# Reordering the last down-projection column groups of a hybrid decoder layer on eight cores

**Trace summary.** One profiled execution on the slowest core, in us unless ns is written; L12 is line 12 of the kernel. 1 busy time (PEld: TensorE's weight loads), 2 busy tenths in 40 slices (PEclk: granted clock), 3 DMA queues, 4 the chain that ended last, 5 costly groups with the idle time before them and its releaser, 6 DMA issues.

```text
span 2688.7 us, 39171 instructions; the slowest of 8 cores (2646.4 to 2688.7 us)
## 1 busy us (share of the span) xinstructions
PE 2568.1 (96%) x13552; PEld 1269.0 (47%) x13552; DVE 1676.4 (62%) x2135; ACT 828.6 (31%) x1633; POOL 388.6 (14%) x348
## 2 busy tenths in 40 slices
PE   6999999999999999999998999899999999999988
PEld 3445674444444444444443677344444444444433
DVE  3643544676856866856457444566776676676648
ACT  3334645332204204204203554423402502501500
POOL 2100000000330330330100000000051051051000
PEclk9999999999999999999999999999999999999999
DMA  9773446636486486486668555753677467467452
GB/s 148 120 126 67 81 79 141 153 64 126 86 170 106 82 174 105 82 174 105 134 119 177 79 84 97 151 130 63 123 126 149 86 123 151 87 121 149 91 126 110
DMA packets 92430, 313.34 MB, mean 117 GB/s; under 512 B 34768, under 2 KB 53840, under 8 KB 60880
## 3 DMA queue, kind: packets, MB, share of 16 engines
q0 software_dynamic: 52992, 236.50, 52.5%
q1 hardware_dynamic: 39248, 74.34, 8.9%
HBM read 467.08 MB, written 23.07 MB: 182 GB/s over the span
## 4 chain that ended last, share of the span: by engine, by line
PE 82%; DVE 6%; DMA 5%; issue 3%; ACT 2%; POOL 1%; DVEq 0%; ACTq 0%; POOLq 0%; SPq 0%
PE psum L427 27%; PE psum L675 26%; PE psum L740 16%; PE psum L769 7%; DVE racc L1053 2%; PE psum L492 2%; DMA wring<-w_down 2%; DMA xreg<-w_down 1%; ACT racc L800 1%; DVE racc L1056 1%; DMA y<-racc 1%; POOL spare L1534 1%; DMA wring<-wring 1%; DVE rext L1053 1%; DMA rexu<-w_gate 1%
## 5 line engine op out<-in xcount | busy, mean ns | idle before, releaser
L1053 DVE TENSOR_TENSOR racc<-racc,psum 128x1024 f32<-128x1024 f32 (+1 forms) x368 | 375.5, 1053 | 258.2 <-PE psum L740 110.0
L427 PE MATMUL psum<-xreg,wring 128*128 128x512 bf16 x1792 | 404.0, 383 | 15.3 <-ACT racc L800 11.1
L427 PE MATMUL psum<-wring,xreg 128*128 128x256 bf16 (+1 forms) x2592 | 350.4, 294 | 1.9 <-DVE rexu L1056 1.9
L427 PEld LDWEIGHTS psum<-wring,xreg 128*128 128x128 bf16 x2592 | 250.4, 98 | 93.3 <-issue 15.1
L427 PEld LDWEIGHTS psum<-xreg,wring 128*128 128x128 bf16 x1792 | 174.5, 99 | 224.1 <-issue 30.1
L1004 ACT COPY misc<-psum 128x512 f32<-128x512 f32 x58 | 34.0, 586 | 640.9 <-PE psum L675 633.8
L675 PE MATMUL psum<-xreg,spare 128*128 128x512 bf16 x928 | 219.2, 379 | 0.0
L740 PE MATMUL psum<-spare,xreg 128*128 128x512 bf16 x768 | 183.9, 401 | 28.2 <-DVE racc L1053 19.1
L675 PE MATMUL psum<-xreg,wring 128*128 128x512 bf16 x928 | 209.8, 379 | 0.0
L1053 DVE TENSOR_TENSOR spare<-wring 128x1024 bf16<-128x1024 bf16 (+1 forms) x186 | 162.4, 877 | 67.7 <-DMA wring<-w_down 54.7
L740 PE MATMUL psum<-wring,xreg 128*128 128x512 bf16 x768 | 169.7, 379 | 2.9 <-DVE xreg L1053 2.9
(11 more groups left out here) (153 smaller groups left out, 3267.1 us busy)
## 6 DMA issues: line engine op xcount, KB each, us to landing
wring<-w_up POOLq DMA_DIRECT2D x64, 1024.0 KB, 13.5
wring<-w_down POOLq DMA_DIRECT2D x60, 1024.0 KB, 10.2
wring<-w_gla POOLq DMA_DIRECT2D x26, 1024.0 KB, 10.4
wring<-wring POOLq DMA_DIRECT2D x24, 1024.0 KB, 8.7
racc<-x_own SPq DMA_DIRECT2D x16, 1024.0 KB, 15.0
y<-racc SPq DMA_DIRECT2D x15, 1024.0 KB, 4.0
rext<-r_saved SPq DMA_DIRECT2D x12, 1024.0 KB, 8.2
xreg<-xT_prev POOLq DMA_DIRECT2D x16, 512.0 KB, 22.3
```

The costliest lines, as they stand in the source:

```text
L427: ins = h.matmul(out, lhsT=lhs(kc), rhs=rhs(kc), start=kc == 0, stop=kc == 15)
L1053: return h.tensor_tensor(out, in0, in1, op)
```

**Old kernel.**

| quantity | value |
|---|---|
| timed runs | 2678.66, 3070.03, 3088.08 us (median 3070.03) |
| profiled execution | 2690.19 us, span of its slowest core 2688.7 us |
| spans of the cores in it | 2646.4 to 2688.7 us |
| granted clock by core | 0.985 to 0.993 |
| PE / DVE / ACT / POOL busy | 96% / 62% / 31% / 14% |
| chain that ended last | PE 82%, DVE 6%, DMA 5%, issue 3%, ACT 2% |

**Task.**

```python
mix = jnp.einsum('bsd,de->bse', concat(gla_out, swa_out), w_out)
x = layer_norm(ALPHA * x + mix, ln1_g, ln1_b)
hdn = jnp.square(jax.nn.relu(jnp.einsum('bsd,df->bsf', x, w_up)))   # 2048 -> 8192
ff = jnp.einsum('bsf,fd->bsd', hdn, w_down)                         # 8192 -> 2048
x = layer_norm(ALPHA * x + ff, ln2_g, ln2_b)
```

**Change tried.** In the first pass the order of the last slice's units changes. Column groups 0 and 1 run as before; of group 2 tiles 0 to 4 run, and tiles 5 to 7 alternate with tiles 0 to 2 of group 3. The centring and rescaling of tiles 0 to 4 stands between the tiles of group 3, each one tile later than its last matmuls; before, tiles 0 and 1 and the centring of tile 2 stood there. So six of these units instead of eleven are left for the attention stage of the second pass, where they alternate with its first units. In the second pass the ring carries column groups 0 and 1 instead of 0 and 3, and the free region carries groups 2 and 3 instead of 1 and 2; the order of the units there (group 0 for all tiles, then groups 1, 2, 3 tile by tile) stays.

```diff
--- before.py
+++ after.py
@@ -102,7 +102,7 @@
 def attention_order(p):
     old = iter([])
     if p == 1:
-        old = iter([("rescale2", 2)] + [(k, t) for t in range(3, 8) for k in ("centre2", "rescale2")])
+        old = iter([(k, t) for t in range(5, 8) for k in ("centre2", "rescale2")])
     o = [("uncarry",)] if p else []
     o += weave([("vband", 0), ("kband", 0), ("vband", 1), ("kband", 1), ("lowgate", 0), ("lowgate", 1), ("decay", 0), ("decay", 1)], (old, 1.0))
     o += [("edge",)]
@@ -190,15 +190,13 @@
                     o.append(("wsum", s + 1, 0))
                 o.append(("phase", s, j, "m7"))
         elif p == 0:
+            o += [("down", 3, q, t) for q in range(2) for t in range(8)] + [("down", 3, 2, t) for t in range(5)]
             lns = []
-            for q in range(4):
-                for t in range(8):
-                    o.append(("down", s, q, t))
-                    if s == 3 and q == 3:
-                        o.append(("stats2", t))
-                        lns += [("centre2", t), ("rescale2", t)]
-                        if t % 3:
-                            o.append(lns.pop(0))
+            for t in range(8):
+                o += [("down", 3, 3, t)] + lns + [("stats2", t)]
+                if t < 3:
+                    o.append(("down", 3, 2, t + 5))
+                lns = [("centre2", t), ("rescale2", t)] if t < 5 else []
         else:
             o += [("down", 3, 0, t) for t in range(8)]
             for t in range(8):
@@ -391,7 +389,7 @@
                 if s < 3:
                     ring += [("wdn", p, s, *qf) for j in range(2) for qf in wdown_order(j)]
                 else:
-                    ring += [("wdn", p, s, q, fh) for q in ((0, 3) if p else range(4)) for fh in range(2)]
+                    ring += [("wdn", p, s, q, fh) for q in ((0, 1) if p else range(4)) for fh in range(2)]
         slot_of = {name: i for i, name in enumerate(ring)}
 
         def slot(name, ncols):
@@ -754,11 +752,11 @@
                 rows = (p, s) == (1, 3)
                 for fh in range(2):
                     if t == 0:
-                        if rows and q in (1, 2):
-                            h.wait_ge(*at(f"wdlate{(q - 1) * 2 + fh}"))
+                        if rows and q in (2, 3):
+                            h.wait_ge(*at(f"wdlate{(q - 2) * 2 + fh}"))
                         else:
                             h.wait_ge(*ring_at(("wdn", p, s, q, fh)))
-                w = [late_w(1 - p, (q - 1) * 2 + fh) if rows and q in (1, 2) else slot(("wdn", p, s, q, fh), 512) for fh in range(2)]
+                w = [late_w(1 - p, (q - 2) * 2 + fh) if rows and q in (2, 3) else slot(("wdn", p, s, q, fh), 512) for fh in range(2)]
                 bk = bank(("down", p, s, q, t), ("z2", p, s, q, t))
                 for fc in range(16):
                     if q == 0 and t == 0 and fc == 0:
@@ -1618,12 +1616,12 @@
                         ring_load(("wup", p, s + 1, 0), w_up[s * 8 + 8], 128)
                         continue
                     if (p, s) == (1, 3):
-                        for q in (0, 3):
+                        for q in (0, 1):
                             for fh in range(2):
                                 ring_load(("wdn", p, s, q, fh), w_down[s * 8 + q * 2 + fh], 512)
                         h.wait_ge(*at("ps", "m4", 1, 3, 7))
                         for i in range(4):
-                            landed(h.dma_start(out=late_w(0, i), in_=w_down[s * 8 + 2 + i].rearrange("p (k n) -> p k n", n=512)), f"wdlate{i}")
+                            landed(h.dma_start(out=late_w(0, i), in_=w_down[s * 8 + 4 + i].rearrange("p (k n) -> p k n", n=512)), f"wdlate{i}")
                         continue
                     pieces = [(half, kg) for half in range(2) for kg in range(4)] if s == 3 else []
                     for q in range(4):
```

**After the run.** New time over old: 0.9961, so close to no change.

The changed kernel took 2676.98 us (median of 14 runs, lowest 2668.24), the kernel before 2685.49 us (median of 14, lowest 2678.66); the ratio is 0.9961, with a 95% interval of 0.9944 to 0.9977, which is about 10 us less. The ratio, unlike the two medians, leaves out executions in which the cores of a die ran at a visibly lower granted clock.

The account below looks back on a forecast made before the run. TensorE, busy almost throughout, was taken to bound the kernel, stopping at only two places; gains of 6 us at the turn and 4 us in the last slice, 10 us from 2678.7, gave 2669 us, range 2653 to 2683.

Parts of the forecast that it names:

- 6 us at the turn: Turn from first to second pass: TensorE goes on at about 1436 instead of 1443.57, less scan losses; estimated gain 6 us.
- 4 us in the last slice: Second pass's last slice: each weight pair needed one tile later, saving 3.6 us, up to 6; counted as 4 us.
- Both mechanisms: At the turn, an earlier third-tile store frees ScalarE; in the last slice, weight pairs are needed one tile later.
- ScalarE's wait for the third tile's store: At the turn: TensorE waits 11.15 us for ScalarE, which waits for this store; finishing the tile 12 us earlier frees it.
- the same 21 us: At the turn: the third tile's store still takes 21 us from issue to landing, so lands at about 1430.
- VectorE's backlog: At the turn: three more tiles' passes before the MLP's end; VectorE ends some 11 us after TensorE, its copy at about 1436.
- the scans behind it: At the turn: VectorE's scans come only after the last rescaling, at about 1443, losing one or two more microseconds.
- a wait of about 4.6 us left: Second pass's last slice: of the waits of 1.65 and 6.26 us, the first goes, the second shrinks to about 4.6 us.
- its 3.6 and its 6: Last slice's gain: one tile, 3.6 us, up to 6 us if the pace holds.
- The other side: At the turn: next pass's first weights land late and VectorE's backlog eats the rest; costs 5 to 10 us, giving 2684 us.
- the two places: TensorE's stops at the turn between passes and in the second pass's last slice; only these can be won or lost.

**Why the prediction was right.**

It said 2669 us, 10 us under the run of 2678.7 us it started from, by 6 us at the turn and 4 us in the last slice. The measured ratio of 0.9961 (0.9944 to 0.9977) is 10 us. Both mechanisms that it named are seen in the profiles; that the sum came out so closely is in part luck, as the end of this section shows.

**The main cause.** TensorE was made to wait at two places by transfers; the change lets the first transfer start earlier and the other be needed later. At the turn between the passes (from TensorE's first matmul of the second pass to its first score matmul) its wait fell from 1.5 to 16.8 us, by core, to 2.8 us on every core (mean length of the turn 63.4 to 57.0 us); in the last slice of the second pass its wait for weights fell from 5.0 to 8.9 us on seven cores (1.7 on the eighth) to 1.4 to 2.8 us (mean length of the slice 119.2 to 113.7 us). With the first pass's new order alone the turn took 57.0 us, the last slice stayed at 119.9, and the kernel took 0.9956 (0.9931 to 0.9981) of the time before; with the second pass's part alone the slice took 113.8 us and the kernel 0.9955 (0.9927 to 0.9984).

**The turn: ScalarE's wait for the third tile's store.** The prediction let VectorE finish that tile 12 us earlier and so freed ScalarE; the profile after shows it finished 6 us before the first pass's last matmul instead of 7 us behind it, and no wait for the store, which ScalarE needs 16.5 us after the end of the pass and which had landed 2.4 to 7.8 us after it. One step was wrong in its detail: the store was to take the same 21 us. It took 8.3 to 13.7 us (before: 11.5 to 26.8). The 21 us were no property of the store. In the old order, with the two weight loads after the turn held back until it had landed, it took 4.2 to 4.5 us, and moving it ahead of the transpose in its queue left it at 10.5 to 22.4. In the changed kernel the store goes out before those loads, but it meets another: on every core one of the two loads issued 10 us ahead of it was still on its way. The sum did not suffer, since 21 us would still have been just early enough. The reordering is not the only way to remove this wait: with the loads held back the turn took 52.4 us on the four cores that were read, against 57.0 in the changed kernel. That edit's whole time was not compared, and it was not run together with the change.

**The turn: VectorE's backlog.** The prediction let VectorE end the pass 11 us after TensorE and TensorE go on 21.5 us after the end of the pass, with 1 to 2 us lost to the scans behind it. Measured: 10 us, 20 us, and 0 to 1.4 us. Without the alternation of the two column groups VectorE's backlog came out at 14 us and the turn at 61.9 us, so nearly 5 us of the turn hang on the alternation: it gives VectorE something to normalise while TensorE still has more than one group's work left.

**The last slice.** The prediction let the transfers land when they did and moved their use one tile of 3.6 us later, with a wait of about 4.6 us left. The mean gain of 5.5 us lies between its 3.6 and its 6. The wait left was 1.4 to 2.8 us. One reason is that the core whose rows it read was among the worst: there the last pair of weights landed 39.7 us after the slice's first matmul, on the seven cores that waited long before at 36.6 to 40.6 us. The other is that the pair did not land when it did: on the eight cores after the change it came at 36.5 to 37.9 us, in the mean 1.4 us earlier, and why is open. On the five cores where the wait was 1.7 us or less the tile behind it ran at full pace (3.61 us), so there the half-paced tile went too.

**The other side.** The prediction's way to a slower kernel was that the next pass's first weights, now issued later (16.5 us before the end of the pass instead of 27), would land late. They did not hold TensorE up on any core: its first matmuls of the second pass follow the last ones of the first without a gap.

**What stays open.** The 10 us cannot be shared out between the two parts. Each part alone is as fast within its interval as both together, although the stages would add up to 12 us; averaged over all eight cores and the runs compared, the spans were 2665.4 us before, 2662.1 with the first part, 2658.6 with the second, 2658.5 with both. Two readings bear on this. First, the turn in the old order took 63.4 us in the profile before, but 59.5 us with the second pass's part alone, which does not touch it; against that the new order gains 2.5 us in the mean and not 6.4, with 6 to 9 us on the four cores that waited long. So the close agreement with the predicted 6 us is partly luck. Second, nothing between the two stretches takes a gain back in the profiled executions: from the first score matmul to the last slice it was 1065.7 us before, 1064.1 with the first part, 1061.6 with the second and 1061.7 with both (means of the eight cores). The prediction held that time could be won or lost only at the two places; these 4 us lie at neither, and no run shows their cause.

The slowest core sets the time, so a gain of the slowest core is not the mean of eight. With the second pass's part alone the four cores that waited 9.0 to 10.3 us at the turn ended at 2668 to 2671 us, the four that waited 1.9 to 2.6 us at 2649 to 2651. Some 11 of these 19 us were there before the turn. A core that waited little loses up to 3 us now (core 6: 54.0 to 57.0). Why some cores wait long in the old order is open: the later of two neighbours did in that run, but not in the profile before.

**What to carry to other kernels.**

A transfer's time from issue to landing in a profile belongs to the traffic that it met, so ask what was issued just before it: of two transfers that go out within a few microseconds, the one that somebody waits for first should go first. Where an engine far from the critical path hands over buffers at a stage's end, reorder the work so that it gets its units earlier, and count the backlog that this leaves behind the stage as the new wait. With several cores read each stretch on all of them, and in more than one execution: a wait that only some cores have counts for the whole if those are the slowest ones, and a stretch that nothing touched can differ by several microseconds.

**What the runs showed of the hardware.**

A store of 1 MB landed in 3.9 us with little traffic, in 4.2 to 4.5 us just behind a transpose in its queue that itself landed in 2.4 us, and in 10.5 to 26.8 us when two weight loads of 1 MB (as written) had gone out up to 6 us before it, on the GpSimd queue. The view of the DMA queues shows the difference on core 5 of the kernel before: packets, MB and share of the 16 engines' time, first in the 3.9 us of the second tile's store (1412.5 to 1416.4), then in the first 8.6 us after the third tile's store was issued (1421.4 to 1430).

```profile
q1 hardware_dynamic: 144, 1.05, 65.2%
```

```profile
q0 software_dynamic: 178, 1.26, 90.1%
q1 hardware_dynamic: 290, 0.10, 10.2%
```

q1 is the queue of the stores and transposes, q0 that of the loads: the loads' packets filled nine tenths of the engines' time, and the store's queue moved a tenth of a megabyte.

The Trainium skill, page "DMA: Bandwidth & Descriptors", section "Queues, rings and completion order", says that each DMA engine takes turns, packet by packet, between the queues that have work. The runs agree in that the other queue's loads and not the order within the store's own queue set its landing. Equal turns alone would give some 9.5 us, an estimate: by the lines above a packet of the loads took 0.70 us, and eight of them per engine, one for each of the store's (128 packets of 8 KB on 16 engines), add 5.6 us to the 3.9. The slowest landings, of 17 to 27 us, are well beyond that; what the transposes and the neighbouring core add was not measured.

TensorE's pace after a short wait was not the same each time: in the last slice, on cores with a mean granted clock of 0.97 and above, the 16 matmuls of a tile took 3.61 us after all waits of 1.4 to 1.95 us, either 3.61 or 5.2 to 5.3 us after those of 1.96 to 2.8 us, and 4.9 to 6.6 us after those of 3.2 us and more. The view of busy time by stretch gives the granted clock, here of the changed kernel's core 5 ahead of the tile that follows its wait of 1.96 us, in it and behind it (stretch, its length, busy time by engine, PEclk, DMA share, GB/s):

```profile
2560.00:2570.00 10.00, 10.00 (x48) 4.48 (x47) 4.14 (x6) 0.00 (x0) 0.00 (x0) 1.00 1.04 218
2576.50:2581.60 5.10, 5.10 (x16) 1.99 (x17) 0.00 (x0) 0.00 (x0) 0.00 (x0) 0.67 0.00 0
2582.00:2592.00 10.00, 10.00 (x49) 4.48 (x47) 8.83 (x9) 0.41 (x2) 0.00 (x0) 1.00 0.25 104
```
